# Five weight units moved ahead of the last key tile, attention steps three units apart, row copies in ten transfers

**Profiler page.** The page is one execution under the profiler, slowest core; times in us unless marked ns, Lnnn a source line. Parts: engine busy times, 40 slices in busy tenths (PEclk is TensorE's granted clock), DMA queues, the critical chain, the costliest instruction groups (busy, mean ns, idle before and its releaser), DMA issues.

```text
span 544.0 us, 8127 instructions; the slowest of 8 cores (527.4 to 544.0 us)
## 1 busy us (share of the span) xinstructions
PE 506.4 (93%) x3078; PEld 372.8 (69%) x3078; DVE 335.0 (62%) x358; ACT 265.9 (49%) x233; POOL 129.9 (24%) x110
## 2 busy tenths in 40 slices
PE   6989999999999999699999979999999999799980
PEld 5886879797968779487889646564465456465580
DVE  2567543364454651484545968677979566588884
ACT  3465442344354530353343577575566565676631
POOL 0204871023150720010001355407480010000002
PEclk9999998999999999899999989999999999899995
DMA  7997878996887989997885999897889979999901
GB/s 170 328 309 248 285 233 241 249 292 168 284 239 249 294 198 150 297 270 170 225 214 182 280 337 312 281 319 272 243 263 320 342 237 240 347 331 348 331 33 40
DMA packets 23951, 138.31 MB, mean 254 GB/s; under 512 B 3982, under 2 KB 4126, under 8 KB 9602
## 3 DMA queue, kind: packets, MB, share of 16 engines
q1 hardware_dynamic: 19032, 124.09, 74.3%
q0 software_dynamic: 4880, 13.69, 9.9%
HBM read 136.56 MB, written 2.31 MB: 255 GB/s over the span
## 4 chain that ended last, share of the span: by engine, by line
PE 74%; DMA 17%; DVE 2%; SPq 2%; issue 2%; ACT 2%; DVEq 1%; ACTq 0%
DMA raw<-units 13%; PE bank L542 12%; PE bank L543 12%; PE bank L544 12%; PE bank L527 8%; PE bank L529 8%; PE bank L528 8%; DMA raw<-x_all 3%; PE bank L582 2%; SPq L392 2%; PE bank L685 1%; PE bank L711 1%; PE bank L746 1%; PE bank L567 1%; PE bank L658 1%
## 5 line engine op out<-in xcount | busy, mean ns | idle before, releaser
L971 DVE TENSOR_TENSOR raw_r<-raw,hi 128x2048 fp32r<-128x2048 f32 (+2 forms) x116 | 248.1, 2145 | 113.8 <-ACT hi L814 113.1
L814 ACT ACTIVATE hi<-raw 128x2048 fp32r<-128x2048 f32 (+2 forms) x116 | 207.5, 1798 | 142.4 <-DMA raw<-units 110.8
L527 PE MATMUL bank<-xall,hi 128*128 128x256 f32 (+1 forms) x384 | 110.3, 287 | 6.7 <-DVE raw_r L971 5.7
L542 PE MATMUL bank<-hi,xo 128*66 128x512 f32 (+2 forms) x272 | 106.0, 391 | 4.6 <-DVE raw_r L971 4.6
L529 PE MATMUL bank<-xall,raw_r 128*128 128x256 f32 (+1 forms) x384 | 109.1, 284 | 0.0
L528 PE MATMUL bank<-xall,hi 128*128 128x256 f32 (+1 forms) x384 | 108.9, 284 | 0.0
L543 PE MATMUL bank<-hi,xo 128*66 128x512 f32 (+2 forms) x272 | 104.8, 387 | 0.0
L544 PE MATMUL bank<-raw_r,xo 128*66 128x512 f32 (+2 forms) x272 | 104.8, 387 | 0.0
L527 PEld LDWEIGHTS bank<-xall,hi 128*128 128x128 f32 x384 | 73.3, 191 | 9.2 <-issue 8.5
L528 PEld LDWEIGHTS bank<-xall,hi 128*128 128x128 f32 x384 | 73.5, 191 | 0.3
L529 PEld LDWEIGHTS bank<-xall,raw_r 128*128 128x128 f32 x384 | 73.1, 190 | 0.0
(11 more groups left out here) (261 smaller groups left out, 596.6 us busy)
## 6 DMA issues: line engine op xcount, KB each, us to landing
raw<-units SPq DMA_DIRECT2D x110, 1024.0 KB, 16.0
raw<-x_all SPq DMA_DIRECT2D x8, 514.0 KB, 12.1
raw<-units SPq DMA_DIRECT2D x8, 256.0 KB, 15.2
raw<-units SPq DMA_DIRECT2D x2, 512.0 KB, 15.1
raw<-x_own SPq DMA_DIRECT2D x1, 640.0 KB
gain_b<-ln POOLq DMA_DIRECT2D x1, 528.0 KB, 9.3
shift_b<-ln POOLq DMA_DIRECT2D x1, 528.0 KB, 14.8
xnat<-x_nat POOLq DMA_DIRECT2D x1, 528.0 KB, 21.1
```

Source lines behind the costliest of these rows:

```text
L527: pe.matmul(out, wh, xall[:, 0, k, cols], start=(k == 0), stop=False)
L542: pe.matmul(out, x[:, k, 0, rows], high[:, cs], start=(k == 0), stop=False)
L814: act.activation(h, r, ACT.Copy).then_inc(hi_done, 1)
L971: dve.tensor_tensor(lo, r, h.bitcast(F32), ALU.subtract).then_inc(lo_done, 1)
```

**Starting point.**

- time, median of 3 runs: 543.59 us (543.22 to 544.02)
- profiled execution, its own time: 545.57 us
- span of the profiled execution, slowest core: 544.0 us (cores: 527.4 to 544.0)
- TensorE busy: 506.4 us (93%)
- VectorE, ScalarE, GpSimd busy: 335.0, 265.9, 129.9 us
- bytes moved by DMA: 138.31 MB, mean 254 GB/s
- mean granted TensorE clock: 0.977

**Reference program.**

```python
def merge_out(x, y_pool, z_pool, o_nsa, z_nsa, g_mrg, w_up_pool, w_up_nsa, w_out, ln_g, ln_b):
    a = (y_pool * jax.nn.silu(z_pool)) @ w_up_pool
    b = (o_nsa * jax.nn.silu(z_nsa)) @ w_up_nsa
    h = (g_mrg[:, :, 0] * a + g_mrg[:, :, 1] * b) @ w_out
    return layer_norm(ALPHA * x + h, ln_g, ln_b)

# input projection: h = x @ w_in + b_in, split into u, z_pool, q, kv (6 kinds x 2 heads), g_nsa, z_nsa, g_mrg
# attention per query: o = g0 * o_cmp + g1 * o_sel + g2 * o_win  (compressed blocks, top-16 selected blocks, window 512)
# sample row: the same with 2048 cached positions gathered by a page table, and a window buffer of 512 rows
# updated window buffer of a sample: kw[:, S_new:], vw[:, S_new:]  (its last 511 cached rows and the new one)
```

**Change tried.**

`BETWEEN` places 41 own units ahead of the last key tile instead of 36, so `ga` 3 to 7 come before it. The steps of the four attention tiles follow each other every three units instead of every four, with shorter distances between the steps of one tile, and the steps of the sample are placed earlier. The last steps stand as many units before or behind the first unit of `a` as before. The two copies of 511 cached rows (73 pieces of 7 rows each) become ten transfers of up to 16 pieces, each issued when one more unit has been used. The gather of the paged key rows uses another pace.

```diff
@@ -69,7 +69,7 @@
 
 
 
-BETWEEN = (0, 5, 4, 4, 4, 4, 4, 3, 3, 3, 2, 0)
+BETWEEN = (0, 5, 5, 5, 4, 4, 4, 4, 4, 3, 3, 0)
 
 
 def unit_order():
@@ -463,9 +463,11 @@
                 store(t)
             chunk_posted(pool, "u", 1)
             pool.dma_start(u_d, uT[:, :, HALO:NX]).then_inc(u_out, 16)
-            for src, dst in ((win_k_d, wink_o), (win_vn_d, winv_o)):
-                pool.dma_start(dst.rearrange("(a b) c -> a (b c)", b=7), src[1:512, :].rearrange("(a b) c -> a (b c)", b=7)
-                               ).then_inc(out_done, 16)
+            copies = [(src[1:512, :].rearrange("(a b) c -> a (b c)", b=7), dst.rearrange("(a b) c -> a (b c)", b=7),
+                       slice(at, min(at + 16, 73))) for src, dst in ((win_k_d, wink_o), (win_vn_d, winv_o)) for at in range(0, 73, 16)]
+            for n, (src, dst, rows) in enumerate(copies):
+                used(pool, after(("w1", 1), 18 + n))
+                pool.dma_start(dst[rows, :], src[rows, :]).then_inc(out_done, 16)
             pool.dma_start(st_o, state_n_d[1:HALO, :]).then_inc(out_done, 16)
             used(pool, ("w1", 3))
             pool.dma_start(mask[:, :], kpos_d.to_broadcast([P, SEQ])).then_inc(mask_in, 16)
@@ -473,7 +475,7 @@
                 store(t)
 
             gather(2, lambda g: kT[:, g, :, :].rearrange("p h t -> p (h t)"), slck_in,
-                   pace=lambda g: late(3 * g // 4))
+                   pace=lambda g: late(g // 2 + g // 8))
             pool.dma_start(wkT[:, :, :].rearrange("p h t -> p (h t)"), win_kT_d).then_inc(win_in, 16)
             pool.dma_start(wvS[:, :, :].rearrange("p w c -> p (w c)"), win_v_d).then_inc(win_in, 16)
 
@@ -494,7 +496,7 @@
                 rows = xnat[0:NR, c * CHUNK:(c + 1) * CHUNK]
                 pool.wait_ge(scaled, c + 1)
                 pool.tensor_tensor(rows, rows, shift_b[0:NR, c * CHUNK:(c + 1) * CHUNK], ALU.add).then_inc(y_first, 1)
-            pool.wait_ge(out_done, 16 * (3 + 4 + 8))
+            pool.wait_ge(out_done, 16 * (len(copies) + 1 + 4 + 8))
             pool.wait_ge(u_out, 16)
             pool.wait_ge(v_stored, 16 * 8)
 
@@ -755,13 +757,13 @@
             side = stages(
                 (after(("gn", 0), 5), turn_gates), (after(("w1", 1), 3), lambda: second_layer(0)),
                 (after(("w1", 3), 3), lambda: second_layer(1)), (late(1), turn_values), (late(2), block_scores),
-                (late(8), turn_blocks), (late(11), sample_blocks), (late(15), group_sums),
-                (late(17), lambda: sample_scores(0)), (late(18), sample_window), (late(21), lambda: sample_scores(1)),
-                (late(27), turn_sample), (late(29), lambda: sample_values(0)), (late(31), lambda: sample_values(1)),
-                (late(33), turn_sample_out))
-            for n, stage in ((7, turn_probs), (3, scores), (10, values)):
+                (late(5), turn_blocks), (late(8), sample_blocks), (late(12), group_sums),
+                (late(14), lambda: sample_scores(0)), (late(15), sample_window), (late(17), lambda: sample_scores(1)),
+                (late(22), turn_sample), (late(24), lambda: sample_values(0)), (late(26), lambda: sample_values(1)),
+                (late(28), turn_sample_out))
+            for n, stage in ((6, turn_probs), (3, scores), (8, values)):
                 for t in range(4):
-                    side.setdefault(late(n + 4 * t), []).append(lambda t=t, stage=stage: stage(t))
+                    side.setdefault(late(n + 3 * t), []).append(lambda t=t, stage=stage: stage(t))
             full, kept = slice(0, NX), slice(HALO - 1, NX)
             whole = slice(0, NR)
             pe.wait_ge(warm, 2)
@@ -927,14 +929,14 @@
             side = stages(
                 (after(("gn", 0), 3), sigmoid_gates), (after(("w1", 1), 1), lambda: sigmoid_hidden(0)),
                 (after(("w1", 3), 1), lambda: sigmoid_hidden(1)), (after(("zn", 7), TURN + 1), sigmoid_z),
-                (late(0), pooled_hi, queries), (late(2), keep_values), (late(5), block_exp), (late(13), sample_block_exp),
-                (after(("ga", 15), TURN + 1), sigmoid_ga), (late(21), sample_window_exp), (late(23), sample_exp),
+                (late(0), pooled_hi, queries), (late(2), keep_values), (late(3), block_exp), (late(10), sample_block_exp),
+                (after(("ga", 15), TURN + 1), sigmoid_ga), (late(17), sample_window_exp), (late(19), sample_exp),
                 (after(("gb", 15), TURN + 1), sigmoid_gb),
-                (late(34), gated_hi))
-            behind = stages(*((late(4 + 4 * t), lambda t=t: exps(t)) for t in range(4)))
+                (late(29), gated_hi))
+            behind = stages(*((late(4 + 3 * t), lambda t=t: exps(t)) for t in range(4)))
             for t in range(4):
-                for n, stage in ((7, keep_probs), (11, keep_out)):
-                    side.setdefault(late(n + 4 * t), []).append(lambda t=t, stage=stage: stage(t))
+                for n, stage in ((6, keep_probs), (9, keep_out)):
+                    side.setdefault(late(n + 3 * t), []).append(lambda t=t, stage=stage: stage(t))
                 side.setdefault(after(("b", 2 * t + 1), TURN + 1), []).append(lambda t=t: merged_hi(t))
             act.wait_ge(warm, 1)
             act.activation(stat[:, 62:63], stat[:, 63:64], ACT.Copy)
@@ -1292,14 +1294,14 @@
                 (after(("w1", 1), 3), lambda: keep_compressed(0)), (after(("w1", 3), 3), lambda: keep_compressed(1)),
                 (after(("gn", 0), 4), dup_gates), (after(("gn", 0), 5), keep_gates), (("kv", 11), pooled),
                 (("kv", 10), sample_queries), (late(0), identity, pooled_lo), (late(1), keep_values), (late(2), block_max),
-                (late(6), block_weights), (late(9), keep_blocks),
-                (late(12), sample_block_max), (late(14), sample_block_probs), (late(16), rank_blocks),
-                (late(18), choose_blocks), (late(19), lambda: sample_max(0)), (late(20), sample_window_max), (late(22), lambda: sample_max(1)),
-                (late(24), sample_probs), (late(27), keep_turned),
-                (late(32), keep_sample_out), (late(33), gate_out), (late(35), gated_lo))
+                (late(4), block_weights), (late(6), keep_blocks),
+                (late(9), sample_block_max), (late(11), sample_block_probs), (late(13), rank_blocks),
+                (late(15), choose_blocks), (late(16), lambda: sample_max(0)), (late(17), sample_window_max), (late(18), lambda: sample_max(1)),
+                (late(20), sample_probs), (late(22), keep_turned),
+                (late(27), keep_sample_out), (late(28), gate_out), (late(30), gated_lo))
             for n, stage in ((3, maxima), (5, weigh)):
                 for t in range(4):
-                    side.setdefault(late(n + 4 * t), []).append(lambda t=t, stage=stage: stage(t))
+                    side.setdefault(late(n + 3 * t), []).append(lambda t=t, stage=stage: stage(t))
             for t in range(4):
                 side.setdefault(("zn", 2 + t), []).append(lambda t=t: pool_sums(t))
                 side.setdefault(after(("b", 2 * t + 1), TURN + 1), []).append(lambda t=t: merged_lo(t))
```

**Forecast.** The prediction took TensorE to bound the kernel, busy 506.4 of 544.0 us, so only gaps and half-clocked time could change. It summed 543.6 - 5 - 1 + 1 = 538.6 us, range 531 to 546.

**Outcome.** Slower: a run takes 3.8% more time than it did.

The changed kernel takes 564.0 us (561.9 to 567.4), the kernel before 543.4 us: a ratio of 1.038 (95% interval 1.034 to 1.042), 20.6 us slower. The profiled execution took 562.75 us; its slowest core (core 5) has a span of 561.2 us, a mean granted TensorE clock of 0.962 (before 0.977) and TensorE busy for 509.5 us (before 506.4). Bytes moved are the same, 138.31 MB. In some executions of the kernels the cores of one die show a lower clock and the time is longer; such executions are left out of all times and ratios here.

What follows compares the result with a forecast made beforehand.

Steps and rivals of the forecast that it cites:

- The early gap: At 180 to 240 us, behind the two copies of cached rows: ten small transfers would win 5 of 7 us.
- The denser first part: At 180 to 240 us: one more weight unit for each of two or three key tiles, limiting the win to 5 of 7 us.
- The attention steps: Around 320 to 340 us: VectorE gets the weighing one unit ahead of its turn, not two; 1 us lost.
- The late gaps: TensorE idle 3.58 us at 300 to 320 us and 3.98 us at 460 to 480 us: both stay, 1 us won.
- The way to the other side: Four attention steps each stall TensorE about 2 us, early idle time merely moves: about 549 us; slower by over 0.2%: chance 0.22.

**Why the prediction was wrong.**

The main cause of the slowdown is a wait on VectorE that the new order laid bare. Before its first pool sum VectorE waits for the store of the pooling input. With five more weight units ahead of the last key tile, two of them ahead of the eighth, the unit to which this sum is tied came to stand directly behind the eighth key tile, before the next units were split. GpSimd issues the store only when that tile is done, though its data was complete 60 us earlier, and the store took 11.6 us to land. VectorE stood for 12.9 us, TensorE for 12.4 us (9.0 to 12.4 us on the eight cores), and from 220 to 230 us its clock was 0.50. Two kernels that differ only in this wait (both with the exponential of the sample's window scores one place later), run on the same chip, took 561.1 and 550.8 us: ratios of 1.036 and 1.0155 to the kernel before, so the wait is worth about 2.1% (10 to 11 us, uncertain by some 5 us) of the 3.8%. In the kernel before, moving the same wait to the first write that needs it changed nothing (547.5 against 547.7 us).

Step by step, as the prediction had it:

- *The early gap: 5 of 7 us won by splitting the row copies into ten transfers.* This is the step that failed: the term had the wrong sign, as it gave the wait for the store no place. It read the gap of 4.6 us near 220 us as a matter of transfers alone, and for the kernel before that was right: ScalarE waited 19.6 us for one unit until 220.6 us while the large copies were under way. But VectorE's waits in the same stretch had a line of 9.7 us for the store, and the step did not ask what would hide it once units moved. The gap grew to 12.4 us. The term was too large even without that wait: with it moved, TensorE's waits at 195 to 260 us sum to 3.7 us (mean of the eight cores) against 4.7 us in the kernel before. Putting the two large copies back made these waits 1.4 and 1.6 us longer in two pairs of kernels and the time 0.3 and 0.5% longer, within the intervals of both.
- *The denser first part would cost 2 of these 7 us.* Mis-placed as well as mis-sized. The prediction looked for it near 200 us. It came at 80 to 90 us, in the dense start of three key tiles with five units each: TensorE busy 5.79 of 10 us at a clock of 0.73, where the kernel before was busy throughout at 0.83. Placing the same 41 units 5, 4, 4, ... took that gap away on all cores. With the store's wait moved and the exponential later it took the kernel from 1.0155 to 1.007, 0.8%, with intervals that overlap a little.
- *The attention steps would cost 1 us, by probabilities weighed one unit ahead of their turn.* For these TensorE waited 0.9 us in the changed kernel, as forecast, and 2.1 us more for the weights of the compressed blocks, which the prediction did not name. The larger cost sat in the sample's steps, where ScalarE was put at the same place as VectorE's maximum and stood 8.6 us for it, so that a later chunk was copied late and TensorE waited 3.6 us near 420 us. One place later for that exponential removed the gap on every core; with the store's wait already gone it was worth 0.9% and 1.3% in two comparisons, with that wait still there 0.2%. In the old placing, with 36 units ahead, the denser steps alone made the kernel 2.6% slower: TensorE waited 3.2 us for the sample's weighted probabilities and 3.8 to 6.7 us near 460 us.
- *The late gaps would both stay and shrink by 1 us.* Undersized. The fetch gap behind the last key tile, 3.6 us with a clock of 0.91 behind it, is gone on all cores; the 2.9 us now idle there are the two attention waits of the step above, at a clock of 1.00. The one near 480 us went from 4.0 us with 0.91 to 1.3 us with 1.00. This gain was real and was more than paid back by the new gaps.
- *The way to the other side: 2 us of waiting per attention tile and an early gap merely moved, 549 us.* Its kind (an in-order wait in front of TensorE) was right, its place was not, and its price, 5.4 us over the kernel before, was a quarter of the 20.6 us that came.

The price of each cause depends on the order in which they are taken away. Taken in one order, the store's wait, the even placing and the exponential give 1.0, 1.2 and 0.9%; in another, the exponential, the wait and the placing give 0.2, 2.1 and 0.8%. The first order rests on two kernels with wide or no intervals, and both orders end at the kernel with all three mended, whose seven executions spread from 545.2 to 555.8 us. What is left there, 0.7% (0.3 to 1.2%; 0.2% by its four shortest executions), belongs to the 41 units and the denser steps together. It was not divided: no kernel was run with 41 units ahead and the old steps. With 36 units ahead the denser steps cost 2.6% alone, so the ranking of causes holds for the whole change and not for its parts taken singly. The whole change, with its two in-order waits and its dense start mended, comes back to the kernel before or stays just above it; no gain over it was measured.

**What to carry to other kernels.**

When work moves along a list that several in-order engines walk, look through the waits of every engine in the stretch, not only of the one that bounds it, and ask of each long one what hides it now and whether that still stands in front of it afterwards. A wait that costs nothing is a condition on the order. Tie it to the first instruction that truly needs it (here the overwriting of the stored columns), and do not give two engines the same place for steps of which one feeds the other. Look at the other end too: here the store stood 60 us behind its data in GpSimd's list, and issuing it earlier was not tried. A gap that has the same length on all cores (3.6 to 3.7 us near 410 to 425 us) points to a chain of engines. One that varies from core to core beside a DMA share near 1 may be a late transfer, but the main gap of this case varied too (9.0 to 12.4 us), beside shares of 1.08 and 0.83, as a store's landing ended it: only the timeline of the engine that was waited for tells the two apart.

**What the runs showed of the hardware.**

- One wait of VectorE holds all that is behind it: 12.88 us without an instruction, with the high parts of two units ready for it at 212.7 us. The Trainium skill, page "DVE: scalar operands, raw-bit mode, write accounting and state across instructions", section 5, states that the engine's queue is one in-order queue; this trace agrees.
- A gap costs more than its length. In the changed kernel the clock was 0.50 from 220 to 230 us, the lower of the two levels (1.2 of 2.4 GHz), behind 12.4 us of waiting that ended near 226 us; without the wait it was 1.00 there. The Trainium skill, page "TensorE: Matmul & The Clock Gate", Part 1, states that the lower clock is the default and that activity releases it; the trace agrees, as the clock was still at 0.50 from 225 to 230 us, when the matmuls had begun again, and 1.00 from 235 us on.
- The same gap does not always give back its time when it is closed. Closing the 3.6 us gap near 420 us (the sample's exponential one place later) was worth 0.2% of the time with the long wait still ahead of it and 0.9 to 1.3% without. The intervals allow for both being equal, so this is a hint only.
